# Rotary row exchange by DMA, a fused scale-mask-maximum softmax with its division in the same beat, and tanh gates in a two-layer hybrid trunk

### What is the reference?

```python
def trunk_layer(x, ...):                      # DEPTH = 2 layers, 256 prompt + 64 sample tokens, D = 2048
    h = rms_norm(x, norm_g)
    proj = h @ w_in                           # a_q, a_k, a_v, a_z, b_u, b_z, c_q, c_k, c_v, c_lr, c_z, gates
    q = rope(rms_norm(a_q, q_norm_g), pos)    # halves of a head (32 rows each) change places
    k = rope(rms_norm(a_k, k_norm_g), pos)
    o_a = sink_attention(q, kb, vb, ...)      # s = q k / 8; m = max(max(s), sink); p = exp(s - m)
                                              # p = p / (sum(p) + exp(sink - m)); p @ v
    o_b, new_pool = multiscale_pool(b_u, ...)
    o_c, new_S = gla_chunked(...)
    branches = [o_a * silu(a_z), o_b * silu(b_z), rms_norm(o_c) * silu(c_z)]
    br = einsum('blnc,ncd->blnd', branches, w_branch)
    merged = sum_n sigmoid(gates_n) * br_n
    return x + merged @ w_out, ...
```

### Which lines change?

Three edits in one kernel. (1) The exchange of 32-row halves for the rotation was four ScalarE copies from `ta` to `tc`; it is four DMA transfers, issued by SyncE, from a buffer `normed` to a buffer `turned`, and the end of the rotation is done at another place of VectorE's program. (2) Scale, mask, sum and row maximum, which were `scalar_tensor_tensor` and `tensor_reduce`, are `tensor_tensor_reduce` instructions, one for each head and key range; the division follows the exponentials in the same beat, ahead of the rest of the beat's vector work. (3) The gates of the last groups take tanh(x/2), from the same ScalarE table as the exponential, in place of the sigmoid.

```diff
+EXP_TANH_TABLE, LN_EXP_TABLE = 0, 6
...
+ROPE_END = {75: ("k_norm", 0), 81: ("q_norm", 0)}
+ROPE_END.update({82 + 4 * k: ("q_norm", k) for k in range(1, 4)})
...
+        turned = place("turned", [P, 2, TOK], at=part_c + 10 * T1)
+        normed = place("normed", [P, 2, TOK], at=part_c + 12 * T1)
...
+        def exchange(e):
+            for q in range(4):
+                e.dma_start(turned[32 * q:32 * q + 32, :, :],
+                            normed[32 * (q ^ 1):32 * (q ^ 1) + 32, :, :]).then_inc(swapped, 16)
...
 def gate_product(l, g):
-                tt(ta[:, :, :], ta[:, :, :], tc[:, :, :], ALU.mult)
-                tt(ta[:, :, :], ta[:, :, :], o[:, i:i + 2, :], ALU.mult)
+                if g < G_CZ:
+                    tt(ta[:, :, :], ta[:, :, :], tc[:, :, :], ALU.mult)
+                    tt(ta[:, :, :], ta[:, :, :], o[:, i:i + 2, :], ALU.mult)
+                else:
+                    stt(ta[:, :, :], tc[:, :, :], 1.0, ta[:, :, :], ALU.add, ALU.mult)
+                    stt(ta[:, :, :], ta[:, :, :], 0.5, o[:, i:i + 2, :], ALU.mult, ALU.mult)
...
 def prompt_softmax(l, j):
-                v(dve.scalar_tensor_tensor(late, side[:, b0:b0 + 2, 0:256], HD ** -0.5, two(amask_p[:, :]),
-                                           ALU.mult, ALU.add))
-                v(dve.scalar_tensor_tensor(early, side[:, b0:b0 + 2, 256:384], HD ** -0.5, two(amask_p[:, 128:256]),
-                                           ALU.mult, ALU.add))
-                v.settle()
-                v(dve.tensor_reduce(small[:, 0:2], late, AX.X, ALU.max))
-                v(dve.tensor_reduce(small[:, 2:4], early, AX.X, ALU.max))
-                v.settle()
                 sink = par[:, l, R_SINK + 2 * j:R_SINK + 2 * j + 2]
-                for i in (0, 2):
-                    v(dve.tensor_tensor(small[:, i:i + 2], small[:, i:i + 2], sink, ALU.max))
+                for i in range(2):
+                    v(dve.tensor_tensor_reduce(late[:, i], side[:, b0 + i, 0:256], amask_p[:, :], HD ** -0.5,
+                                               sink[:, i:i + 1], ALU.add, ALU.max, small[:, i:i + 1]))
+                    v(dve.tensor_tensor_reduce(early[:, i], side[:, b0 + i, 256:384], amask_p[:, 128:256], HD ** -0.5,
+                                               sink[:, i:i + 1], ALU.add, ALU.max, small[:, 2 + i:3 + i]))
...
 VectorE, each beat
-                for name, k, _ in STEPS.get(beat - 2, ()):
-                    if name in ("k_norm", "q_norm"):
-                        rope_end(l, name, k)
...
-                    vector_probs(l, beat)
                     split_lo_to(Q + 2)
-                    vector_softmax(l, beat)
                     if scored_at(beat):
+                        vector_softmax(l, beat)
                         split_lo_to(Q + 3)
+                        vector_probs(l, beat)
                     vector_part(l, beat)
+                    if beat in ROPE_END:
+                        rope_end(l, *ROPE_END[beat])
...
 ScalarE, gate_take and the exchange
+                        act.activation(tc[:, :, :], ta[:, :, :], ACT.Tanh, scale=0.5).then_inc(gate_sigmoid, 1)
...
-                        vec("normed", l, (name, k))
-                        for q in range(4):
-                            ins = act.activation(tc[32 * q:32 * q + 32, :, :], ta[32 * (q ^ 1):32 * (q ^ 1) + 32, :, :],
-                                                 ACT.Copy)
...
 SyncE, after the load of weight block Q
+                for name, k, _ in STEPS.get(Q % BEATS - RAWS, ()):
+                    if name in ("k_norm", "q_norm"):
+                        wait_mark(sp, "normed", Q // BEATS, (name, k))
+                        exchange(sp)
```

More of the change, by code:

```diff
@@ L60 @@
 MIX_ORDER = (BR_B, BR_C, BR_A)
-LN_EXP_TABLE = 6
+EXP_TANH_TABLE, LN_EXP_TABLE = 0, 6
 STATES = 3
@@ L780, in rope_pair @@
                 from_act()
-                stt(ta[:, :, :], ta[:, :, :], col(l, g), tb[:, :, :], ALU.mult, ALU.mult)
+                stt(normed[:, :, :], ta[:, :, :], col(l, g), tb[:, :, :], ALU.mult, ALU.mult)
                 v.mark("normed", l, (name, k))
-                v(dve.tensor_tensor(out, ta[:, :, :], cosb, ALU.mult))
+                v(dve.tensor_tensor(out, normed[:, :, :], cosb, ALU.mult))
             def rope_end(l, name, k):
                 out = k_a[:, :, :] if name == "k_norm" else q_a[:, 2 * k:2 * k + 2, :]
-                dve.wait_ge(swapped, 5 * l + (1 if name == "k_norm" else 2 + k))
-                tt(tc[:, :, :], tc[:, :, :], sinb, ALU.mult)
-                tt(out, out, tc[:, :, :], ALU.add)
+                dve.wait_ge(swapped, 64 * (5 * l + (1 if name == "k_norm" else 2 + k)))
+                tt(turned[:, :, :], turned[:, :, :], sinb, ALU.mult)
+                tt(out, out, turned[:, :, :], ALU.add)
                 if name == "q_norm":
@@ L844, in sample_softmax @@
                 new = amask_s[:, 128 + 2 * k * SMP:128 + 2 * (k + 1) * SMP].rearrange("p (b k) -> p b k", b=2)
-                v(dve.scalar_tensor_tensor(p3[:, :, 0:128], s3[:, :, 0:128], HD ** -0.5, two(amask_s[:, 0:128]),
-                                           ALU.mult, ALU.add))
-                v(dve.scalar_tensor_tensor(p3[:, :, 128:192], s3[:, :, 128:192], HD ** -0.5, new, ALU.mult, ALU.add))
+                for b in range(2):
+                    v(dve.tensor_tensor_reduce(p3[:, b, 0:128], s3[:, b, 0:128], amask_s[:, 0:128], HD ** -0.5,
+                                               col(l, R_SSINK), ALU.add, ALU.max, small[:, 2 + b:3 + b]))
                 v.settle()
-                v(dve.tensor_reduce(small[:, 0:2], p3, AX.X, ALU.max))
-                v.settle()
-                v(dve.tensor_scalar(small[:, 0:2], small[:, 0:2], col(l, R_SSINK), None, ALU.max))
+                for b in range(2):
+                    v(dve.tensor_tensor_reduce(p3[:, b, 128:192], s3[:, b, 128:192], new[:, b], HD ** -0.5,
+                                               small[:, 2 + b:3 + b], ALU.add, ALU.max, small[:, b:b + 1]))
                 v.settle()
@@ L871, in vector_probs @@
             def vector_probs(l, beat):
-                for name, k in PROBS_AT.get(beat, ()):
+                for name, k, _ in STEPS.get(beat, ()):
                     if name == "scores":
@@ L1072, in _, with use_table, use_exp @@
             table = [None]
+            def use_table(*sets):
+                if table[0] not in sets:
+                    act.add_instruction(mybir.InstLoadActFuncSet(name=nc.get_next_instruction_name(),
+                                                                 act_func_set_id=sets[0]))
+                    table[0] = sets[0]
             def use_ln_exp():
[L1076 to L1079, removed]
+                use_table(LN_EXP_TABLE)
+            def use_exp():
+                use_table(EXP_TANH_TABLE, LN_EXP_TABLE)
             hi_next = [FIRST]
@@ L1175, in gate_take @@
                 if g in GATED:
[L1176 to L1180, removed]
+                    if g < G_CZ:
+                        vec("taken", l, g)
+                        act.activation(tc[:, :, :], ta[:, :, :], ACT.Sigmoid).then_inc(gate_sigmoid, 1)
+                        table[0] = None
+                    else:
+                        use_table(EXP_TANH_TABLE)
+                        vec("taken", l, g)
+                        act.activation(tc[:, :, :], ta[:, :, :], ACT.Tanh, scale=0.5).then_inc(gate_sigmoid, 1)
                 if g == GATED[-1]:
@@ L1262, in scalar_part @@
                         p, small = probs[k % 2], smalls[k % 2]
-                        use_ln_exp()
+                        use_exp()
                         vec("masked", l, k)
@@ L1301, in scalar_part @@
                     gate_high(l, g)
-                for name, k, _ in STEPS.get(beat - 1, ()):
-                    if name in ("k_norm", "q_norm"):
-                        vec("normed", l, (name, k))
-                        for q in range(4):
-                            ins = act.activation(tc[32 * q:32 * q + 32, :, :], ta[32 * (q ^ 1):32 * (q ^ 1) + 32, :, :],
-                                                 ACT.Copy)
[L1309 to L1312, removed]
                 if TAKEN_AT.get(beat, 0) >= G_CZ:
@@ L1351, in scalar_part @@
                         act.wait_ge(s, n)
-                        if name == "q_norm":
-                            vec("roped", l, ("q_norm", k - 1) if k else ("k_norm", 0))
                         a(act.activation(tc[:, :, :], ta[:, :, :], ACT.Square))
@@ L1377, in _ @@
                     scalar_part(l, beat)
+                table[0] = None
                 for j in range(PAIRS):
                     mix_pair(l, j)
-                table[0] = None
                 Q0 = BEATS * l + IN_BEATS + MIX_BEATS
```

### What does the profiler show before the change?

One profiled execution on the slowest core, in us unless ns is written; L12 is line 12 of the kernel. 1 busy time (PEld: TensorE's weight loads), 2 busy tenths in 40 slices (PEclk: granted clock), 3 DMA queues, 4 the chain that ended last, 5 costly groups with the idle time before them and its releaser, 6 DMA issues.

```text
span 2299.0 us, 40263 instructions
## 1 busy us (share of the span) xinstructions
PE 2282.6 (99%) x16664; PEld 2236.1 (97%) x16664; DVE 1371.7 (60%) x2350; ACT 1014.1 (44%) x1816; POOL 70.8 (3%) x108
## 2 busy tenths in 40 slices
PE   9999999999999999999999999999999999999999
PEld 9999999899999999999999999988999999999999
DVE  6767757765455455456657778578654555455443
ACT  5444356754333333333344443566533333333332
POOL 0100100000000000000001001000000000000000
PEclk9999999999999999999999999999999999999999
DMA  7443653334444444445554436533344444444454
GB/s 279 145 152 130 229 184 119 104 117 154 147 149 154 147 148 153 149 148 197 191 208 137 150 128 237 181 116 105 120 150 153 147 149 154 147 150 153 148 195 154
DMA packets 97559, 360.79 MB, mean 157 GB/s; under 512 B 11408, under 2 KB 11664, under 8 KB 96544
## 3 DMA queue, kind: packets, MB, share of 16 engines
q1 hardware_dynamic: 86976, 314.48, 41.2%
q0 software_dynamic: 9680, 42.36, 5.2%
q10 hardware_dynamic: 720, 1.36, 0.2%
HBM read 341.59 MB, written 20.50 MB: 158 GB/s over the span
## 4 chain that ended last, share of the span: by engine, by line
PE 91%; DVE 5%; ACT 3%; issue 1%; DMA 0%; ACTq 0%; DVEq 0%
PE main L1550 85%; PE side L1550 5%; DVE w_lo L444 1%; PE side L1554 1%; ACT tc L1307 1%; ACT w_hi L1099 1%; ACT probs L1267 0%; DVE small L811 0%; DVE q_a L459 0%; DVE probs L806 0%; DVE tc L459 0%; ACT tb L1119 0%; DVE ta L463 0%; DVE ta L513 0%; DVE q_a L783 0%
## 5 line engine op out<-in xcount | busy, mean ns | idle before, releaser
L444 DVE TENSOR_TENSOR w_lo<-raw,w_hi 128x512 fp32r<-128x512 f32 x1192 | 791.9, 697 | 526.6 <-ACT w_hi L1099 520.9
L1550 PE MATMUL main<-xg_hi,w_hi 128*128 128x320 f32 x3488 | 1092.9, 313 | 1.0 <-DVE w_lo L444 0.9
L1550 PE MATMUL main<-xg_hi,w_lo 128*128 128x320 f32 x3488 | 1077.7, 309 | 0.0
L1550 PE MATMUL main<-xg_lo,w_hi 128*128 128x320 f32 x3488 | 1077.6, 309 | 0.0
L1099 ACT ACTIVATE w_hi<-raw 128x512 fp32r<-128x512 f32 x1192 | 715.2, 626 | 701.6 <-PE main L1550 679.9
L1550 PEld LDWEIGHTS main<-xg_hi,w_hi 128*128 128x128 f32 x3488 | 654.8, 188 | 10.7 <-issue 3.4
L1550 PEld LDWEIGHTS main<-xg_lo,w_hi 128*128 128x128 f32 x3488 | 655.1, 188 | 1.9
L1550 PEld LDWEIGHTS main<-xg_hi,w_lo 128*128 128x128 f32 x3488 | 654.8, 188 | 0.0
L1550 PE MATMUL main<-branch_hi,w_hi 128*128 128x320 f32 x768 | 237.3, 309 | 0.0
L1550 PE MATMUL main<-branch_lo,w_hi 128*128 128x320 f32 x768 | 237.3, 309 | 0.0
L1550 PE MATMUL main<-branch_hi,w_lo 128*128 128x320 f32 x768 | 237.3, 309 | 0.0
(11 more groups left out here) (234 smaller groups left out, 1296.0 us busy)
## 6 DMA issues: line engine op xcount, KB each, us to landing
raw<-in_w_stream SPq DMA_DIRECT2D x595, 512.0 KB, 3.3
state<-in_state POOLq DMA_DIRECT2D x16, 512.0 KB, 6.2
out_state_s<-state POOLq DMA_DIRECT2D x16, 512.0 KB, 3.0
w_pool<-in_w_pool POOLq DMA_DIRECT2D x2, 1024.0 KB, 7.9
cache_k<-in_cache_k POOLq DMA_DIRECT2D x2, 1024.0 KB, 5.0
cache_v<-in_cache_v POOLq DMA_DIRECT2D x2, 1024.0 KB, 7.0
out_k_window<-in_cache_k_tok POOLq DMA_DIRECT2D x2, 960.0 KB, 10.1
out_new_v_s<-in_cache_v_tok POOLq DMA_DIRECT2D x2, 960.0 KB, 11.7
```

The source lines that it names most:

```text
L444: dve.tensor_tensor(w_lo[Q % RAWS][:, half], raw[Q % RAWS][:, half], w_hi[Q % HIS][:, half].bitcast(F32), ALU.subtract).then_inc(lo_ready, 1)
L1550: return pe.matmul(out, lhsT, rhs, start=start, stop=stop)
```

### How fast was the old version?

| | |
|---|---|
| median of 3 runs | 2300.53 us (2300.32 to 2301.46) |
| the profiled execution | 2300.78 us, span 2299.0 us |
| granted TensorE clock | 1.0 of full speed |
| TensorE busy | 2282.6 us (99%), 16664 matmuls |
| VectorE busy | 1371.7 us (60%) |
| ScalarE busy | 1014.1 us (44%) |
| TensorE busy in the attention stage, 380 to 460 us | 74.9 of 80 us |
| VectorE, ScalarE busy there | 62.4 and 57.3 of 80 us |
| mean traffic of the DMA engines | 157 GB/s |

### What happened to the run time?

The edit hardly moved the run time (-0.46%).

The kernel with the change takes 2290.88 us (median of 6 runs, 2289.56 to 2291.69) against 2300.57 us before (median of 6 runs here, 3 of them those of the table above); the ratio is 0.9954, 95% interval 0.9944 to 0.9965. The profiled execution took 2289.56 us, with a span of 2287.8 us, 11.2 us less than before. TensorE's idle time in the span fell from 16.4 to 7.2 us (span less busy time), so 9.2 of the 11.2 us are idle time that went.

The account below looks back on a forecast made before the run. The prediction took TensorE to bound the kernel. The division would end about 1.2 us earlier against a mean wait of 0.95 us, so 8.5 of 9.5 us go: 2300.5 - 8.5 = 2292.0 us, range 2289.0 to 2296.5.

Parts of the forecast that it names:

- The bound and the prize: TensorE, busy 2282.6 of 2299.0 us, bounds the kernel; 8.5 of its 9.5 us waiting for VectorE's division would go.
- The main step: On VectorE in the attention stages, gate products move behind the division, taking 1.6 us out ahead of it.
- the 1.3 us given back: VectorE waits about 2.7 us for the exponentials, weight halves hide 1.3, so some 1.3 us of the gain is lost.
- The softmax: The separate reductions ahead of the division go, estimated at 0.9 us for the pair less the accumulator reads.
- The copies: Removed copies count only as far as they shorten TensorE's wait for the division; no size of their own given.
- The wait for the exponentials: VectorE waits for two exponentials of 0.50, two shorter and four accumulator reads of 0.19, about 2.7 us.
- The strongest way to the other side: VectorE queues for exponentials and transferred rows; TensorE waits 0.5 us in each of 24 softmaxes, 2304 us; slower overall 0.05.
- DMA: Rotation transfers have more than a beat to land; SyncE, waiting for normed rows before weight loads, has five buffers of slack.

### Why was the prediction right in the time and wrong in its reason?

**The bound and the prize: right.** The prediction said that TensorE sets the time, that nearly all there was to win was its 9.5 us of waiting for the division of the probabilities in ten places, five in each of the two layers, and that 8.5 us of it would go, to 2292.0 us. All 9.5 us went; the kernel takes 2290.88 us, 9.7 us less than before. The idle time of TensorE in the two attention stages fell from 10.6 to 1.7 us.

**The main cause of the gain.** The waits were the overrun, 0.15 to 1.46 us, of a chain that runs through two engines: ScalarE's high parts, VectorE's low parts, softmax, exponentials, division. Two of the parts each use up most of it alone. With the row exchange by DMA and the end of the rotation at its later place, and nothing else, the kernel took 2293.43 us, 7.3 us less; with the fused softmax alone 2292.92 us, 7.8 us less; with the tanh gates alone 2299.10 us, 1.6 us less, which is not clear of noise. The three together, with the division in its old place, take 10.75 us (2300.53 to 2289.78), where their separate gains add to 16.6 before rounding: once a wait is zero the next part has nothing to take.

**The main step: wrong.** The prediction put the change of order first: the gate products would move behind the division, "and so takes 1.6 us out ahead of it". They do move, and the division does come earlier. But with that order alone the kernel took 2308.16 us against 2300.69, 7.5 us slower, and with everything but the order it took 2289.78 us, as fast as the whole. What shortens the division's path on VectorE lengthens ScalarE's: ScalarE's first late gate waits for the end of the last rotation and for the read of that group, both pushed behind the division, and its copy of the transposed probabilities, which TensorE needs one beat later, is queued behind that gate. TensorE then waited 2.87 us in one piece for ScalarE, and ran some 6 us at half clock behind it. Its waits in each attention stage summed to about as much as before (5.3 against 5.2 us), and the lower clock cost about 3.2 us more. The step looked at what stands ahead of the division on VectorE and not at what another engine waits for among the work that is moved.

**One wait taken for ten.** The 1.6 us were also read from the last of five waits in each layer and used for all. At the first three of each layer no gate product stands ahead of the division, and VectorE already stood for the exponentials. The second wait of the kernel before, from its timeline:

```profile
379.48 1.29 DVE L444 TENSOR_TENSOR w_lo<-raw,w_hi 128x512 fp32r<-128x512 f32 x2
381.47 0.16 DVE L459 TENSOR_TENSOR small<-small 128x4 f32<-128x4 f32 x1 [0.70 <-ACT small L1269]
383.03 0.85 PE L1554 MATMUL side<-const,probs 128*128 128x128 f32 x6 [0.88 <-DVE probs L834]
```

So at six of the ten waits neither the 1.6 us won nor the 1.3 us given back was there; only the fourth and fifth of each layer had other work in that place, 2.5 us of the rotation's end and 1.6 us of gate products. That the sum still came to 8.5 of the 9.5 us is in part luck: the order, with its 1.6 us, was not needed, and parts that the prediction gave no term or too little did the work.

**The softmax: right in size, wrong in weight.** The prediction gave 0.9 us for the reductions less the accumulator reads. From the start of the softmax to its last small result it was 2.70 us before and 1.81 after, 0.89 us. Taken off ten waits of 0.15 to 1.46 us it is worth 7.4 us by itself, and the wait list of the kernel with that part alone shows 2.1 us left of 9.5.

**The copies: missed.** The prediction let the copies count "only as far as they shorten that wait" and gave them no term. They were 3.0 us of ScalarE for each rotation, and with the 2.5 us of the rotation's end on VectorE they made the softmax of one step begin 2.9 us after its scores; after the change it begins 0.05 us after them. How much of that is the copies and how much the place of the rotation's end, no run separates. Without the exchange by DMA and that move, and with all the rest, the kernel took 2295.45 us, about 5 us less than before and not 10.

**The wait for the exponentials: too large.** The prediction gave 2.7 us for them and 1.3 us of standing. From the last small result to the last exponential it is 2.0 us, since each accumulator read overlaps the next instruction, and VectorE stands 0.70 us. It did so at ten of the sixteen prompt softmaxes before, 7.0 us in all, and at all sixteen after, 11.2 us.

**The strongest way to the other side.** The prediction's 2304 us, by VectorE standing for exponentials and rows while TensorE starves, did not come for the whole change. The order alone did lose 7.5 us, but there TensorE waited for ScalarE's copy of the transposed probabilities and then ran at the lower clock.

**DMA: right but for one read.** The prediction gave the transfers more than a beat to land. They land in 2.1 us in the median, before VectorE comes to read them in nine of ten rotations; in one it stood 0.4 us for them. The weight loads keep their 3.3 us.

### What carries over to other kernels?

When the bounding engine waits a little in many places for the end of a chain, measure each part of a bundle alone: any part that shortens the chain by more than the overrun wins nearly everything, gains do not add, and a part can hide behind the others while it costs time by itself. Before work is moved back on one engine to bring a result forward, list what other engines wait for among the work that is moved. A copy on an engine that is only 44% busy can still lengthen a wait, if it stands in front of something that the critical chain needs. A chain that was read at one wait holds for the others only after each has been looked at.

### What did the runs show of the hardware that was not expected?

- With the division moved ahead and nothing else changed, one wait of 2.87 us in TensorE's stream was followed by 1.2 GHz in both layers of both traces, for about 6 us in three of these stages and 3.5 us in the fourth. With the tanh gates added, waits of 1.95 and 1.96 us were followed by the full clock in one layer and the lower clock in the other. With the fused softmax added too, waits of up to 1.64 us were followed by the full clock. Where the lower clock was absent or shorter, TensorE waited longer for ScalarE, and the sums of both came out within 0.4 us of each other in two pairs of stages; that the one stands in for the other is argued, not shown.
- The mean clock of an execution is recorded as 1.000 or 0.999 even where nothing differs in the kernel. Of 18 executions of the kernel before on one chip, those at 1.000 took 2300.0 to 2300.7 us and those at 0.999 2301.5 to 2303.0. In traces at 0.999, such as that of the tanh gates alone, the clock is 0.94 between 32 and 60 us, although TensorE is busy for all 28 us; in those at 1.000 it is 1.00 there. What starts it stays open. All five executions with the exchange by DMA alone were at 0.999 and four of five with the fused softmax alone at 1.000; against the executions of the kernel before at the same mean clock the exchange gains 8.3 us (2301.7 to 2293.43) and the fused softmax 7.3 us (2300.2 to 2292.9), so which of the two is worth more depends on the comparison.
- The fused scale, mask and maximum takes 480 ns for 256 scores and 346 ns for 128, each with an accumulator read of 82 ns behind it; the two plain instructions that it replaces took 685 and 686 ns for 512.
